# Down projection of 16 of 44 feed-forward blocks in seven products, the last four output chunks tile by tile

### What is the reference?

```python
D_MODEL = 2048; D_FF = 5632          # 16 and 44 blocks of 128
x = layer_norm(DEEPNORM_ALPHA * x + mix, ln1_g[l], ln1_b[l])
# SwiGLU channel mixer
f = (jax.nn.silu(x @ w_gate[l]) * (x @ w_up[l])) @ w_down[l]
x = layer_norm(DEEPNORM_ALPHA * x + f, ln2_g[l], ln2_b[l])
```

### Which lines change?

The hidden blocks are split: part a is the first FA = 16, part b the other 28. Part b's down projection is the loop of before with 28 matmuls for 44. Part a's is done between blocks 15 and 16 of the feed-forward: eight units n, each of 512 output columns (chunk j = n // 2) by four token tiles (two of either half), as a 2 x 2 block product over output columns, token halves and an inner dimension that is split by even and odd blocks: seven products of 2 x 8 matmuls of 256 columns. VectorE makes the sums of hidden blocks (`h_pair`, after each odd block) and of weights (`wa_piece` for chunk 0, in blocks 6, 8, 10 and 12; `wa_P`, `wa_S`, `wa_D` for chunks 1 to 3, within units 1, 3 and 5). A unit adds ALPHA * x1, read from DRAM into `aR` and written back to `x1d`, so that the second part adds without a factor. Row buffers `aR` and sum buffers `aS` are doubled. The weights of chunks 1 to 3 are cast into DRAM (`d_wab`) during blocks 4, 7 and 10, and loaded from there. Chunks 4 to 7 of part b run tile by tile, with rows `Yr` of 1024 columns for 512. Of `hT` 28 blocks are held at a time for 44; part b's weights have four buffers and a fifth in two pieces.

```diff
+FA = 16
+PA = FA // 2
+FB = NF - FA
+NU = 8
 GU_ORDER = [(f, tb) for tb in range(2) for f in range(NC)]
 
-DN_ORDER = ([(c, t) for c in range(6) for t in range(8)] + [(6, 0), (6, 1), (7, 0), (7, 1)]
-            + [(c, t) for t in range(2, 8) for c in (6, 7)])
+DN_ORDER = [(c, t) for c in range(4) for t in range(8)] + [(c, t) for t in range(8) for c in range(4, 8)]
+WD_OF = (0, 1, 2, 3, 4, 0, 1, 2)
...
-    hTa = A("hTa", [128, 32, 1024], BF16, 0)
-    hTb = A("hTb", [128, 12, 1024], BF16, 120 * K)
+    hT = A("hT", [128, FB, 1024], BF16, 0)
+    hS = A("hS", [128, PA, 1024], BF16, 32 * K)
+    hP = A("hP", [128, PA, 512], BF16, 48 * K)
+    wa = [A("wa0", [128, FA, 512], BF16, 120 * K), A("wa1", [128, FA, 512], BF16, 150 * K)]
+    waP = A("waP", [128, PA, 256], BF16, 136 * K)
+    waS = A("waS", [128, FA, 256], BF16, 196 * K)
+    aS = [[A(f"aS{i}{b}", [128, 512], F32, (off + 2 * i) * K) for i in range(2)] for b, off in enumerate((168, 140))]
+    aU = A("aU", [128, 512], F32, 204 * K)
+    aR = [A("aR0", [128, 4, 512], F32, 172 * K), A("aR1", [128, 4, 512], F32, 56 * K)]
...
-    wd0 = [A(f"wd0{i}", [128, 11, 256], BF16, off * K) for i, off in enumerate((196, 172, 188, 144))]
-    wdb = [A("wdA", [128, NF, 256], BF16, 150 * K), A("wdB", [128, NF, 256], BF16, 96 * K)]
+    wdb = [A(f"wd{i}", [128, FB, 256], BF16, off * K) for i, off in enumerate((120, 88, 102, 150))]
+    wd4 = [A("wd4a", [128, 16, 256], BF16, 56 * K), A("wd4b", [128, 12, 256], BF16, 144 * K)]
     Y0 = A("Y0", [128, 8, 256], F32, 180 * K)
-    Y1 = A("Y1", [128, 4, 8, 256], F32, 64 * K)
-    Y5 = A("Y5", [128, 8, 256], F32, 172 * K)
-
-    Yr = [A(f"Yr{i}", [128, 512], F32, (188 + 2 * i) * K) for i in range(4)]
+    Y1 = A("Y1", [128, 3, 8, 256], F32, 64 * K)
+    Yr = [A(f"Yr{i}", [128, 1024], F32, off * K) for i, off in enumerate((172, 176, 188, 192))]
     ln2g = A("ln2g", [128, 2048], F32, 196 * K)
-    ln2bl = A("ln2bl", [128, 1536], F32, 144 * K)
...
+                def down_product(ps, h, w, first, ks):
+                    for a in range(2):
+                        for k in ks:
+                            ins = e.matmul(ps[:, 256 * a:256 * a + 256], lhsT=h(a, k), rhs=w(k), start=first and k == 0 and a == 0,
+                                           stop=(k == PA - 1), skip_group_check=True)
+                    return ins
...
+                    h1 = (b1, lambda a, k: hP[:, k, tok(0, a)], lambda k: waP[:, k, :])
+                    h2 = (b2, lambda a, k: hS[:, k, tok(1, a)], lambda k: W[:, 2 * k, 0:256])
+                    h5 = (b5, lambda a, k: hS[:, k, tok(0, a)], lambda k: W[:, 2 * k + 1, 256:512])
+                    h6 = (b6, lambda a, k: hT[:, 2 * k, tok(1, a)], lambda k: waS[:, 2 * k, :])
+                    if n == 0:
+                        wa_loaded(e, 0)
+                        e.wait_ge(waP_ready, 1)
+                        e.wait_ge(waS_ready, 1)
+                        e.wait_ge(hs_ready, PA - 1)
+                        for p in (h1, h2, h5, h6):
+                            down_product(*p, True, range(PA - 1))
+                        e.wait_ge(hs_ready, PA)
+                        last = range(PA - 1, PA)
+                        down_product(*h1, True, last).then_inc(m1_done, 1)
+                        down_product(*h2, True, last).then_inc(m2_done, 1)
+                        down_product(*h5, True, last).then_inc(m5_done, 1)
+                        down_product(*h6, True, last).then_inc(full[PS["a6", n][0]], 1)
+                    else:
+                        ks = range(PA)
+                        e.wait_ge(waP_ready, j + 1)
+                        down_product(*h1, True, ks).then_inc(m1_done, 1)
+                        wa_loaded(e, j)
+                        down_product(*h2, True, ks).then_inc(m2_done, 1)
+                        down_product(*h5, True, ks).then_inc(m5_done, 1)
+                        e.wait_ge(waS_ready, j + 1)
+                        down_product(*h6, True, ks).then_inc(full[PS["a6", n][0]], 1)
+                    e.wait_ge(s1_ready, of_unit(n))
+                    down_product(b1, lambda a, k: hT[:, 2 * k + 1, tok(0, a)], lambda k: waS[:, 2 * k + 1, :], False,
+                                 range(PA)).then_inc(full[PS["a1", n][0]], 1)
+                    e.wait_ge(waD_ready, j + 1)
+                    e.wait_ge(s2_ready, of_unit(n))
+                    down_product(b2, lambda a, k: hT[:, 2 * k + 1, tok(1, a)], lambda k: W[:, 2 * k + 1, 0:256], False,
+                                 range(PA)).then_inc(full[PS["a2", n][0]], 1)
+                    e.wait_ge(t_ready, of_unit(n))
+                    down_product(b5, lambda a, k: hT[:, 2 * k, tok(0, a)], lambda k: W[:, 2 * k, 256:512], False,
+                                 range(PA)).then_inc(full[PS["a5", n][0]], 1)
...
                 for i, f in enumerate(range(NC, NF)):
+                    if f == FA:
+                        for n in range(NU):
+                            down_unit(n)
                     w, s = gu[f % 3], ws[i % 2]
...
                 for c, t in DN_ORDER:
-                    if t == 0 and 0 < c < 7:
-                        e.wait_ge(wd_in[c % 2], 64 * (c // 2 + (c % 2)))
+                    if t == 0:
+                        e.wait_ge(wd_in[WD_OF[c]], 32 if c < 5 else 64)
                     ps = begin(("dn", c, t))
-                    for k in range(NF):
-                        if (c, t) == (0, 0) and k % 11 == 0:
-                            e.wait_ge(wd0_in[k // 11], 16)
-                        if c == 0 and t % 4 == 0 and k == NF - 1:
+                    for k in range(FB):
+                        if c == 0 and t % 4 == 0 and k == FB - 1:
                             e.wait_ge(h_done, 2 * (NF - NC) - 1 + t // 4)
-                        if (c, t) == (7, 0) and k % 11 == 0:
-                            e.wait_ge(wd7_in[k // 11], 16)
-                        ins = e.matmul(ps[:, 0:256], lhsT=hT_ap(k, slice(t * 128, (t + 1) * 128)), rhs=wd_of(c, k),
-                                       start=(k == 0), stop=(k == NF - 1))
+                        ins = e.matmul(ps[:, 0:256], lhsT=hT_ap(FA + k, slice(t * 128, (t + 1) * 128)), rhs=wd_of(c, k),
+                                       start=(k == 0), stop=(k == FB - 1))
...
+                def h_pair(p, steps):
+                    f1, f2 = hT[:, 2 * p, :], hT[:, 2 * p + 1, :]
+                    if 2 * p + 1 < NC:
+                        for tb in range(2):
+                            wait_free(e, ("up", 2 * p, tb))
+                            wait_free(e, ("up", 2 * p + 1, tb))
+                    else:
+                        e.wait_ge(h_done, 2 * (2 * p + 2 - NC))
+                    e.tensor_tensor(out=hS[:, p, :], in0=f1, in1=f2, op=ALU.add)
+                    e.tensor_tensor(out=hP[:, p, :], in0=f1[:, 0:512], in1=f2[:, 512:1024], op=ALU.add).then_inc(dve_step, 1)
+                    steps += 1
+                    e.wait_ge(dve_step, steps)
+                    e.tensor_tensor(out=f1[:, 512:1024], in0=f1[:, 512:1024], in1=f1[:, 0:512], op=ALU.subtract)
+                    e.tensor_tensor(out=f2[:, 0:512], in0=f2[:, 0:512], in1=f2[:, 512:1024],
+                                    op=ALU.subtract).then_inc(hs_ready, 1)
+                    return steps
...
+                def wa_P(j):
+                    W = wa[j % 2]
+                    wa_loaded(e, j)
+                    e.wait_ge(m1_done, of_unit(2 * j - 1))
+                    e.tensor_tensor(out=waP[:, :, :], in0=W[:, 0:FA:2, 0:256], in1=W[:, 1:FA:2, 256:512],
+                                    op=ALU.add).then_inc(waP_ready, 1)
+                def wa_S(j):
+                    W = wa[j % 2]
+                    wa_loaded(e, j)
+                    wait_full(e, ("a1", 2 * j - 1))
+                    e.tensor_tensor(out=waS[:, :, :], in0=W[:, :, 0:256], in1=W[:, :, 256:512],
+                                    op=ALU.add).then_inc(waS_ready, 1)
+                def wa_D(j):
+                    W = wa[j % 2]
+                    e.wait_ge(waP_ready, j + 1)
+                    e.wait_ge(waS_ready, j + 1)
+                    e.tensor_tensor(out=W[:, 0:FA:2, 256:512], in0=W[:, 0:FA:2, 256:512], in1=W[:, 1:FA:2, 256:512],
+                                    op=ALU.subtract)
+                    e.tensor_tensor(out=W[:, 1:FA:2, 0:256], in0=W[:, 1:FA:2, 0:256], in1=W[:, 0:FA:2, 0:256],
+                                    op=ALU.subtract).then_inc(waD_ready, 1)
...
+                def down_sums(n, steps):
+                    j, u = n // 2, n % 2
+                    b1, b2, b5, b6 = [bank((m, n))[:, :] for m in ("a1", "a2", "a5", "a6")]
+                    (S1, S2), U = [x[:, :] for x in aS[n % 2]], aU[:, :]
+                    R = {(r, c): aR[n % 2][:, 2 * r:2 * r + 2, 256 * c:256 * c + 256] for r in range(2) for c in range(2)}
+                    e.wait_ge(m5_done, of_unit(n))
+                    e.wait_ge(s2_ready, of_unit(n))
```

(224 more changed lines are left out.)

49 lines of the change are left out of this document (26 added, 23 removed).

### What does the profiler show before the change?

One profiled execution on the slowest core, in us unless ns is written; L12 is line 12 of the kernel. 1 busy time (PEld: TensorE's weight loads), 2 busy tenths in 40 slices (PEclk: granted clock), 3 DMA queues, 4 the chain that ended last, 5 costly groups with the idle time before them and its releaser, 6 DMA issues.

```text
span 1569.8 us, 25739 instructions; the slowest of 8 cores (1556.1 to 1569.8 us)
## 1 busy us (share of the span) xinstructions
PE 1524.3 (97%) x9390; PEld 869.2 (55%) x9390; DVE 891.1 (57%) x1536; ACT 312.1 (20%) x552; POOL 118.5 (8%) x156
## 2 busy tenths in 40 slices
PE   6999989999999999999999999999999999999997
PEld 2474544455555544444444444444444488888886
DVE  1672000068888877885776677667766611111177
ACT  2210001134444442233111221121112100000000
POOL 4100000000100010000000000000000100000000
PEclk9999999999999999999999999999999999999999
DMA  9999874737888292743766556555655698664433
GB/s 136 170 171 178 142 127 64 148 58 123 135 144 141 60 305 72 214 158 83 114 93 106 81 89 95 86 81 87 95 87 81 97 176 167 123 149 79 119 130 121
DMA packets 151845, 191.78 MB, mean 122 GB/s; under 512 B 54402, under 2 KB 98178, under 8 KB 150315
## 3 DMA queue, kind: packets, MB, share of 16 engines
q0 software_dynamic: 67456, 125.58, 50.3%
q1 hardware_dynamic: 81180, 59.84, 13.9%
q10 hardware_dynamic: 3087, 4.72, 1.6%
HBM read 281.30 MB, written 39.10 MB: 204 GB/s over the span
## 4 chain that ended last, share of the span: by engine, by line
PE 82%; DVE 6%; DMA 5%; issue 4%; ACT 2%; DVEq 0%; POOL 0%; ACTq 0%; SPq 0%; POOLq 0%
PE psf L737 32%; PE psf L775 20%; PE psf L438 13%; PE psf L515 9%; DMA kvs<-wkv 2%; PE psf L427 2%; DMA T<-tz 2%; PE psf L669 1%; PE psf L413 1%; DMA xTo<-xTo 1%; PE psf L418 1%; DVE xr L1333 1%; DMA ln1b<-ln1b 1%; DVE xr L1317 1%; PE psf L529 1%
## 5 line engine op out<-in xcount | busy, mean ns | idle before, releaser
L737 PE MATMUL psf<-x1T,gu 128*128 128x512 bf16 x656 | 148.3, 379 | 0.0
L737 PE MATMUL psf<-xs,gu 128*128 128x512 bf16 x656 | 148.3, 379 | 0.0
L737 PE MATMUL psf<-x1T,ws 128*128 128x512 bf16 x656 | 148.3, 379 | 0.0
L515 PE MATMUL psf<-xTh,wv 128*128 128x512 bf16 x512 | 125.8, 379 | 0.0
L515 PE MATMUL psf<-xTo,wv 128*128 128x512 bf16 x512 | 125.2, 379 | 0.0
L1455 DVE SCALAR_TENSOR_TENSOR Y<-Y,psf 128x256 f32<-128x256 f32 x48 | 20.2, 420 | 183.9 <-PE psf L775 166.6
L775 PE MATMUL psf<-wdB,hTa 128*128 128x256 bf16 x1024 | 117.0, 273 | 0.0
L438 PE MATMUL psf<-wv,xTh 128*128 128x512 bf16 x512 | 111.0, 379 | 0.0
L737 PEld LDWEIGHTS psf<-x1T,gu 128*128 128x128 bf16 x656 | 64.2, 98 | 77.4
L737 PEld LDWEIGHTS psf<-x1T,ws 128*128 128x128 bf16 x656 | 64.2, 98 | 77.4
L737 PEld LDWEIGHTS psf<-xs,gu 128*128 128x128 bf16 x656 | 64.2, 98 | 77.4
(11 more groups left out here) (210 smaller groups left out, 2203.5 us busy)
## 6 DMA issues: line engine op xcount, KB each, us to landing
gu<-wgu POOLq DMA_DIRECT2D x44, 1024.0 KB, 9.6
wdB<-wd POOLq DMA_DIRECT2D x12, 704.0 KB, 16.3
wdA<-wd POOLq DMA_DIRECT2D x12, 704.0 KB, 21.9
xTh<-xTh POOLq DMA_DIRECT2D x8, 1024.0 KB, 45.0
wv<-winqk POOLq DMA_DIRECT2D x8, 1024.0 KB, 8.9
wob<-wout POOLq DMA_DIRECT2D x4, 2048.0 KB, 21.6
woc<-wob POOLq DMA_DIRECT2D x8, 1024.0 KB, 11.9
xr<-xo SPq DMA_DIRECT2D x8, 768.0 KB, 5.2
```

What stands on the lines that cost most here:

```text
L515: ins = e.matmul(ps[:, :], lhsT=sl[:, k, c0:c0 + 128], rhs=rhs, start=(k == 0), stop=(k == 15))
L737: ins = e.matmul(ps[:, :], lhsT=w(k), rhs=x(k), start=start and k == 0, stop=stop and k == 7, skip_group_check=not start)
```

### How fast was the old version?

| | |
|---|---|
| time, median of 3 executions | 1572.72 us (1572.04 to 1576.43) |
| span of the profiled execution, slowest core | 1569.8 us (cores 1556.1 to 1569.8) |
| busy share PE / PEld / DVE / ACT / POOL | 97% / 55% / 57% / 20% / 8% |
| mean DMA rate | 122 GB/s |
| chain that ended last | PE 82%, DVE 6%, DMA 5%, issue 4%, ACT 2% |
| of it L737 (seven products of the feed-forward) | 32% |
| of it L775 (down projection) | 20% |

### Did it help?

The kernel now needs 0.72% more time.

The changed kernel takes 1583.88 us (median of 4 executions, 1583.31 to 1587.77) against 1572.81 us for the kernel before: a ratio of 1.0072, 95% interval 1.0042 to 1.0102. It is slower by some 11 us, where 10.9 us of gain had been forecast. In some executions, of any of the kernels, the cores of one die or of both ran at a lower granted clock and the time was longer, up to 1845 us; every time given here is the median of the other executions.

A forecast was written before the change was run, and what follows sets the result against it. TensorE was taken to set the pace, with no wait to gain from. Terms of -13.9 + 1 + 1 + 1 = -10.9 us gave about 1562 us, with a range of 1556 to 1573.

The forecast's parts named there:

- The saving: Down projection of 16 blocks: eight units of seven products drop 128 matmuls of 256 columns, 108.8 ns each, saving 13.9 us.
- entry and exit: Going into the seven-product units and back to block 16 of the feed-forward: 1 us added.
- VectorE was right: In feed-forward blocks, the added sums take VectorE from 8.4 to 10.4 of 12.1 us, mostly beside TensorE.
- the allowance of 1 us for the transfers: Feed-forward and units: rewrites between wgu loads, second weight chunk landing just in time within 24 us; 1 us added.
- The strongest way to the other side: Rewrites delay each third wgu load, weight chunks reach units late: some 18 us TensorE idle, 1580 us; slower, chance 0.09.
- The end: The kernel's last store grows from 256 to 512 KB, 2.0 to 3.3 us: 1 us added.

### Why was the prediction wrong?

**The main cause.** Weights of 16 hidden blocks are rewritten into DRAM, three times 2 MB, while the feed-forward loads 1 MB for each block of 12.1 us. The rewrites delay those loads, VectorE waits for them with the next block's weight sums, and TensorE waits for VectorE. With the rewrites left out and other weights of the same shape loaded in their place, the changed kernel took 1559.7 us against 1566.4 for the kernel before on the same chip, and on four cores TensorE's stretch from the first seven-product block to the last matmul was 790.2 to 790.6 us; with them it is 800.7 to 815.6 us, and before the change it was 803.1. The rewrites alone, put into the kernel before, cost 19.5 us (1585.9 us). That less the 12.9 us saved (below) makes, as an estimate, 6.6 of the 11.1 us by which the changed kernel is slower; the rest, 4.5 us, is of the size of a second wait that it has at block 17 of the feed-forward (below).

**The saving was right.** The down projection of 16 hidden blocks, done in eight units of seven products, drops 128 matmuls of 256 columns, forecast at 13.9 us less 1 us for entry and exit. Where nothing stood in the way (no rewrites, four cores) TensorE's stretch shrank from 803.1 to 790.2 us, 12.9 us, with 0.6 us of idle time still in it.

**VectorE was right.** It makes the added sums, and was forecast at 10.4 us of work in a block of 12.1, and to fit. Without the rewrites it was busy 90.63 of 110 us (10.0 us a block), and TensorE's idle time on that core was 0.6 us in 790.

**The step that failed was the allowance of 1 us for the transfers.** On the slowest core the changed kernel's stretch is 25.4 us longer than it is on the same core without rewrites (815.6 - 790.2): 17.8 us more idle time (18.4 - 0.6), and 7.6 us beside it. Most of the 7.6 us is a lowered clock. After the stops of 4.75, 4.17, 2.55 and 5.55 us the next eight matmuls took 3.36, 3.07, 3.31 and 3.28 us from the first start to the start behind them, where 1.73 is the pace, and the eight after that took 2.38 us behind the first stop: 6.8 us together.

The prediction put three rewrites of 21.6 us each between the loads of 9.6 us and gave 1 us for it. By its own times to landing one rewrite and three loads (50.4 us) are longer than the three blocks that hold them (36.3 us), so they had to overlap, and it did not add up the DMA engines' time. From 760 to 920 us the cast queue of the kernel before moved 14.85 MB at a share of 60.2%, which would be 154 GB/s at full share; in the changed kernel it moved 20.88 MB at 90.3%, 144 GB/s at full share. At that rate, as an estimate, a 2 MB rewrite fills the engines for 14.5 us. Three loads at a share of 0.56 fill 20.3 of the 36.3 us: 34.8 of 36.3 us were spoken for, before the 2 MB of chunk 0 that are loaded in block 2. Rewrites took 27.2 us to land, and the load behind the first took 22.97 us, where 9.2 is the median on that core without rewrites.

**The strongest way to the other side was the nearest to what happened**, and had been given a chance of 0.09. It said that the rewrites delay each third load and that weight chunks come late for their units, with 18 us of idle time and 1580 us; the slowest core shows 18.4 us. That the sum agrees is in part chance. Waits behind the rewrites make some 12 us of it. The other half did not come: no unit waited for its weight chunk. In its place TensorE stood 0.9 to 5.6 us at block 17 on seven cores (5.6 on core 6), whose weights lie where unit 6's rows have to be stored from first. With the rewrites moved ahead of the feed-forward this wait was there on seven cores (0.6 to 10.1 us); with that store left out as well, on none. The clock was in no term.

**The end was mis-sized by 1 us.** A last store of 512 KB for 256 KB was to cost 1 us, and it lands in 3.2 us where it took 2.0. But from the last matmul to the end the slowest core takes the same 10.4 us in both kernels (1559.4 to 1569.8, and 1571.7 to 1582.1).

**What stays open.** Without the rewrites the time fell by 6.7 us, and not by 12.9. In the profiled execution four cores waited 1.0 to 4.5 us for a weight load of part b some 705 us into the stretch, which is part of the difference; how much of the median it makes was not tried. Without rewrites no core waited at block 17, and with the rewrites over long before it seven did: what makes the store and the load behind it land late enough to be felt is not shown, and the run without rewrites also loaded its chunks from another tensor. That the rewrites delay the loads is shown; that they do so by the DMA engines' busy time, and not by the memory behind them, which no run here tells apart, is argued from the shares above. Nor was it tried whether rewrites in smaller pieces would pass unnoticed.

### What carries over to other kernels?

Before transfers are put between loads that have slack, add up the DMA engines' busy time and not only the time to landing: with loads at a share of 0.56 to 0.60, 2 MB more in three blocks took the share above 0.9, and the loads behind them came late. A helper engine whose program takes up the next block's load first passes its delay on to the present block, so the slack of a load ends where the helper reaches it. Work moved off the path is to be tried alone in the old kernel: the rewrites alone showed +19.5 us there, and moved ahead of the feed-forward they cost more still (1604.97 us against 1566.4), so the second place tried was not free either.

### What did the runs show of the hardware?

- A 2 MB rewrite from f32 to bf16 in DRAM slows transfers of another issuing engine too: with three of them issued from GpSimd ahead of the feed-forward, loads of 128 KB on SyncE's queue took 15.5 to 31.6 us to land (median of a core), not 4.3 to 10.5.
- A stop of TensorE costs more than its length. After 4.75 us of idle time eight matmuls of 512 columns took 3.57 us for 1.89, and on core 6 17.8 us of added idle time came with 7.6 us more, 6.8 of them in matmuls at a lowered clock.
- All eight cores run the same program, but the delay differed: the same three rewrites lengthened the stretch of the kernel before by 8.2 us on core 4 and by 23.0 us on core 6.
